# Turning the recurrence's output by 32x32 squares on VectorE in an encoder layer on one core

### Which function is being tuned?

```python
xn = _rmsnorm(x, norm_pre_w[l])
h = xn @ w_in[l]                                  # 2048 x 13312 weights
...
o_a = _neighbourhood_attention(...) * silu(na_z)
o_b = _hgrn2_bidirectional(q, f_fwd, f_bwd, i, lb)   # (T, heads, 128)
o_b = _rmsnorm(o_b, hg_norm_w) * silu(hg_z)
y = g_a * (o_a @ w_branch[l, :NA_WIDTH]) + g_b * (o_b @ w_branch[l, NA_WIDTH:])
x = x + _rmsnorm(y @ w_out[l], norm_post_w[l])
```

### What does the change do?

The two TensorE transposes per head and their semaphore go. VectorE reads the scaled output from SBUF and writes it turned into the buffer `o_sq` (now also `o_t`), in sixteen instructions of 32 partitions x 64 elements per head, written in steps of four elements; it then reads `o_t` in place of PSUM. This comes in slot 8 (in slot 7 of the tail, for the last head), between the gating of `hth` and the final multiplication. Level 0 of the recurrence uses the queries as they are, and the keys are scaled by the factor of the neighbouring step; one multiplication of 128x256 on VectorE per head goes, and a buffer shrinks by a third.

```diff
@@ dec_of
-            return q_dec[:, level, :], k_dec[:, level, :]
+            if level == 0:
+                return hq, k_dec[:, 0, :]
+            return q_dec[:, level - 1, :], k_dec[:, level, :]
@@
+        def turned_output(q, b):
+
+            src = o_h[STRIP * q:STRIP * (q + 1), STRIP * b:STRIP * (b + 1)]
+            src = bass.AP(src.tensor, src.offset, [list(src.ap[0]), [P, 2], [1, STRIP]])
+            at_col = ROWS * STRIP * (q % 2) + q // 2
+            dst = o_t[STRIP * b:STRIP * (b + 1), at_col:at_col + STRIP]
+            dst = bass.AP(dst.tensor, dst.offset, [list(dst.ap[0]), [2, 2], [ROWS, STRIP]])
             return dst, src
@@ decayed, on VectorE
-                nc.vector.tensor_tensor(sides(q_out, q_out, half), sides(hq, hq, half), sides(suf_b, pre_f, half), ALU.mult)
-                nc.vector.tensor_tensor(sides(k_out, k_out, half), sides(key_f, key_b, half),
-                                        sides(suf_f, pre_b, half), ALU.mult).then_inc(dec_ready, 1)
+                if level == 0:
+                    behind = sides(pre_f, suf_b, half, half, 0)
+                else:
+                    nc.vector.tensor_tensor(sides(q_out, q_out, half), sides(hq, hq, half), sides(suf_b, pre_f, half),
+                                            ALU.mult)
+                    behind = sides(suf_f, pre_b, half)
+                nc.vector.tensor_tensor(sides(k_out, k_out, half), sides(key_f, key_b, half), behind,
+                                        ALU.mult).then_inc(dec_ready, 1)
@@ hgrn_out, on VectorE
+                dve.wait_ge(o_scaled, g * 2 + 2)
+                for q in range(P // STRIP):
+                    for b in range(P // STRIP):
+                        ins = nc.vector.transpose(*turned_output(q, b))
+                ob_s.done(ins)
                 ob_s.settle(dve)
                 ob_s.end()
-                dve.wait_ge(o_turned, g + 1)
-                nc.vector.scalar_tensor_tensor(out=o_h, in0=ps_tr[:, T:2 * T], scalar=column(half_hgw, g), in1=hth,
+                nc.vector.scalar_tensor_tensor(out=o_h, in0=o_t, scalar=column(half_hgw, g), in1=hth,
                                                op0=ALU.mult, op1=ALU.mult).then_inc(ob_ready, 1)
@@ on TensorE
-            def turn_out(g):
-                pe.wait_ge(o_scaled, g * 2 + 2)
-                for i in range(2):
-                    c = slice(i * P, (i + 1) * P)
-                    ins = nc.tensor.matmul(by_columns(ps_tr[:, T:2 * T])[:, 2 * i:2 * i + 2, :], o_h[:, c],
-                                           block[:, 0, :].rearrange("p (r c) -> p r c", r=2), start=True, stop=True,
-                                           is_transpose=True)
-                ins.then_inc(o_turned, 1)
...
-                if s == (6 if g == NG else 7):
-                    turn_out(g - 1)
```

More of the change, by code:

```diff
@@ L141, in encoder_layer @@
             hg[:, i, :] for i in range(13))
-        q_dec = sb("q_dec", [P, 3, T])
+        q_dec = sb("q_dec", [P, 2, T])
         k_dec = sb("k_dec", [P, 3, T])
@@ L162, in encoder_layer @@
         y_sums = (o_sq, o_h)
+        o_t = o_sq
         post_w = wide[:, :, :].rearrange("p a b -> p (a b)")
@@ L228, in encoder_layer @@
         hg_out, ss_done = sem("hg_out"), sem("ss_done")
-        ms_ready, rst_ready, o_scaled, o_turned = (
-            sem("ms_ready"), sem("rst_ready"), sem("o_scaled"), sem("o_turned"))
+        ms_ready, rst_ready, o_scaled = sem("ms_ready"), sem("rst_ready"), sem("o_scaled")
         ob_ready, ob_hi, ob_lo = sem("ob_ready"), sem("ob_hi"), sem("ob_lo")
@@ L290, in turned_square @@
             dst = bass.AP(dst.tensor, dst.offset, [list(dst.ap[0]), [2 * SEEN, 2], [SEEN + SQ, halves], [1, SQ]])
+            return dst, src
+        def turned_output(q, b):
[4 more added lines that the diff above has]
+            dst = bass.AP(dst.tensor, dst.offset, [list(dst.ap[0]), [2, 2], [ROWS, STRIP]])
             return dst, src
@@ L715, in _ @@
             take_s = Steps(take_step, len(LOW_LEVELS) + 3)
-            na_s, hg_s, ob_s = Steps(na_step, 3), Steps(hg_step, 2 * 2 + 1 + 2 * (LEVELS - 1)), Steps(ob_step, 1)
+            na_s, hg_s, ob_s = Steps(na_step, 3), Steps(hg_step, 2 * 2 + 1 + 2 * (LEVELS - 1)), Steps(ob_step, 2)
             def split_lo(n, r, h):
```

### What did one profiled run look like?

How to read it: one execution, slowest core, us unless ns; L and a number is a source line. 1 busy time by engine, 2 the same in 40 slices (tenths; PEclk the granted TensorE clock), 3 DMA queues, 4 the chain that set the end, 5 groups by cost and what they waited for, 6 DMA issues and landing times.

```text
span 801.2 us, 13827 instructions
## 1 busy us (share of the span) xinstructions
PE 792.6 (99%) x5636; PEld 688.7 (86%) x5636; DVE 621.0 (78%) x1103; ACT 392.0 (49%) x666; POOL 25.6 (3%) x45
## 2 busy tenths in 40 slices
PE   9999999999999999999999999999999999999996
PEld 7888888888888888888888888888888888888885
DVE  7677658889889889889889889889875887864543
ACT  7565454544444445445445445445445555544442
POOL 5000000000000000000000000000000000000002
PEclk9999999999999999999999999999999999999999
DMA  9967497756756756757657657657667776567522
GB/s 326 395 226 218 109 245 198 209 159 184 201 159 187 197 160 192 192 160 197 187 160 202 183 161 204 178 162 197 169 167 196 219 206 178 191 242 281 174 91 106
DMA packets 239280, 155.62 MB, mean 194 GB/s; under 512 B 3952, under 2 KB 220272, under 8 KB 238576
## 3 DMA queue, kind: packets, MB, share of 16 engines
q1 hardware_dynamic: 238352, 151.05, 64.7%
q10 hardware_dynamic: 864, 3.68, 1.2%
HBM read 151.56 MB, written 2.10 MB: 192 GB/s over the span
## 4 chain that ended last, share of the span: by engine, by line
PE 96%; DMA 1%; DVE 1%; SPq 1%; ACT 1%; issue 0%; DVEq 0%; POOL 0%
PE psum L1161 47%; PE psum L1169 25%; PE psum L1391 4%; PE psum L1393 4%; PE psum L1392 4%; PE psum L1223 3%; PE psum L1225 3%; PE psum L1224 3%; DMA raw<-in_w_in 1%; PE psum L1304 1%; PE psum L1274 1%; PE psum L1252 1%; PE psum L1293 1%; SPq L374 0%; PE psum L1239 0%; PE psum L1266 0%
## 5 line engine op out<-in xcount | busy, mean ns | idle before, releaser
L722 DVE TENSOR_TENSOR w_lo<-raw,w_hi 128x1024 fp32r<-128x1024 f32 x268 | 317.4, 1220 | 67.2 <-ACT w_hi L484 67.1
L1161 PE MATMUL psum<-act_hl,w_hi 128*128 128x512 f32 x1408 | 335.9, 391 | 0.0
L1161 PEld LDWEIGHTS psum<-act_hl,w_hi 128*128 128x128 f32 x1408 | 258.8, 188 | 50.1
L484 ACT ACTIVATE w_hi<-raw 128x1024 fp32r<-128x1024 f32 x268 | 270.2, 1053 | 60.0 <-PE psum L1393 27.0
L1169 PE MATMUL psum<-act_hl,w_lo 128*128 128x256 f32 x1408 | 184.8, 284 | 0.0
L1169 PEld LDWEIGHTS psum<-act_hl,w_lo 128*128 128x128 f32 x1408 | 178.7, 191 | 5.1
L498 ACT ACTIVATE part<-psum 128x256 f32<-128x256 f32 x88 | 33.8, 384 | 231.9 <-PE psum L1169 231.9
L1161 PE MATMUL psum<-branch_hl,w_hi 128*128 128x512 f32 x256 | 61.1, 391 | 0.0
L1161 PEld LDWEIGHTS psum<-branch_hl,w_hi 128*128 128x128 f32 x256 | 47.1, 188 | 9.1
L1391 PE MATMUL psum<-w_hi,act_hl 128*128 128x512 f32 x128 | 49.8, 389 | 0.0
L1392 PE MATMUL psum<-w_lo,act_hl 128*128 128x512 f32 x128 | 49.8, 389 | 0.0
(11 more groups left out here) (134 smaller groups left out, 611.8 us busy)
## 6 DMA issues: line engine op xcount, KB each, us to landing
raw<-in_w_in SPq DMA_DIRECT2D x100, 1024.0 KB, 5.8
raw<-in_w_branch SPq DMA_DIRECT2D x16, 1024.0 KB, 6.0
raw<-in_w_out SPq DMA_DIRECT2D x16, 1024.0 KB, 5.1
raw<-in_w_in SPq DMA_DIRECT2D x8, 256.0 KB, 5.7
raw<-in_w_in SPq DMA_DIRECT2D x4, 512.0 KB, 8.7
big<-in_x_rows SPq DMA_DIRECT2D x2, 1024.0 KB, 15.1
big<-in_x_rows ACTq DMA_DIRECT2D x2, 1024.0 KB, 6.2
big<-in_x_turned SPq DMA_DIRECT2D x7, 256.0 KB, 6.9
```

The source lines that it names most:

```text
L484: nc.scalar.activation(w_hi[:, (2 * r + h) % HALVES, :], raw[:, r, 1024 * h:1024 * (h + 1)], ACT.Copy).then_inc(hi_ready, 1)
L722: nc.vector.tensor_tensor(w_lo[:, i, :], raw[:, r, 1024 * h:1024 * (h + 1)], w_hi[:, i, :].bitcast(F32), ALU.subtract).then_inc(lo_ready, 1)
L1161: nc.tensor.matmul(sums[h][:, :], w_hi[:, i, w], operand[:, k, :], start=k == 0 if whole else k % 8 == 0, stop=False, skip_group_check=True)
```

### How fast was the old version?

| what | before |
|---|---|
| median time | 802.9 us |
| profiled execution: its time, its span | 803.04 us, 801.2 us |
| busy PE (matmul) | 792.6 us (99%) |
| busy VectorE | 621.0 us (78%) |
| busy ScalarE | 392.0 us (49%) |
| chain that ended last | PE 96% |
| granted TensorE clock, mean | 0.999 |
| L767, VectorE's 32-row transposes of the attention weights | x96, 291 ns mean |
| L739, taking a tile into `hg`, mostly read in steps of four elements | x32, 568 ns mean |

### What did the forecast say?

The prediction took TensorE, busy 99% of the span, to bound the kernel. It summed -1.9 us saved, +1.0 us of group stalls and +2.2 us at the tail's end to +1.3 us: 804.2 us, range 801.6 to 808.0.

### Did it help?

The kernel now needs 1.1% more time.

The changed kernel takes 811.44 us (811.05 to 812.09), the kernel before 802.65 us beside it: 8.8 us more, ratio 1.0112, 95% interval 1.01 to 1.0124. The forecast was 804.2 us in a range of 801.6 to 808.0 us: missed, on the high side.

The account below looks back on a forecast made before the run.

Parts of the forecast that it names:

- What removing the TensorE transposes is worth: Two transposes per head taken from TensorE, which bounds the kernel: 0.24 us saved per head, 1.9 us over eight.
- That level 0's multiplication gains nothing: The multiplication removed from VectorE lies in a slot where VectorE then waits for TensorE anyway; nothing was counted.
- Which two places TensorE would wait at: The taking of tile 8 in each of seven groups, and once the last head at the end of the tail.
- The price of a transpose: Sixteen added VectorE transposes per head: 0.235 us each, 3.8 us, perhaps about 0.27 us each, 4.3 us.
- The wait per group: Tile 8 taken later in seven groups: no stall to about 0.3 us each, counted 0.15 us, 1.0 us in all.
- The wait at the end of the tail: Last head ready too late for the first branch tile: one stall of 1.8 to 2.3 us, counted as 2.2 us.
- strongest way upwards: The slow case: 0.3 us per VectorE transpose and 0.7 us of stall in each group, about 808 us.

### Why was the prediction wrong?

The main cause of the 8.8 us (802.65 to 811.44 us): sixteen short VectorE transposes per head, 4.74 us in one piece, were put ahead of two things that TensorE waits for. In seven groups they delay the taking of tile 8 (VectorE's last step on its product), and each wait costs 0.81 us, 5.7 us in all; at the end of the tail they delay the last head, which costs 4.7 us once. Against that stand 1.9 us saved. With tile 8 taken before the transposes the kernel took 806.1 us, with the last head alone put back on TensorE 806.5 us, and with both 801.05 us, 1.3 us under the kernel before.

- **What removing the TensorE transposes is worth: right.** The forecast was 0.24 us per head; the tile went from 5.80 to 5.56 us. With both waits repaired and seven heads still turned by VectorE, the kernel gained 1.3 us of the 1.7 us forecast for seven.
- **That level 0's multiplication gains nothing: right as far as the path goes.** The forecast counted nothing, as VectorE waits in that slot anyway. It does, though the wait is recorded as one for ScalarE (0.52 us), and only ScalarE's own, just before, as one for TensorE. With this part of the change alone the kernel took 803.5 against 802.6 us. TensorE's course through groups and tail was not slower; the 0.9 us isn't explained.
- **Which two places TensorE would wait at: right.** The forecast named tile 8 in seven groups and the first branch tile, and no other new wait of weight appeared.
- **The price of a transpose: too low.** The forecast took 0.235 us from the shortest form in the trace, which writes neighbouring elements, and let it rise to "about 0.27 us", a figure that no row gave: 3.8 to 4.3 us per head. With a write of every fourth element an instruction takes 0.284 us and sixteen take 4.74 us. Written contiguously they took 0.235 us and 3.97 us, and the whole kernel 804.1 us, 7.3 us less and about what was forecast for the changed one: through the two waits below, these 0.8 us per head carry most of the miss. The Trainium skill ("SBUF — State Buffer", Door 1: The DMA port swizzle) says that SBUF has lines of 16 bytes and that each access that moves to a new line pays; four float32 elements are 16 bytes, so by that rule every element written here moves to a new line, and the two runs agree with it.
- **The wait per group: the step that failed most.** The forecast had tile 8 done at 210.3 to 210.85 us, where TensorE would want it at 210.6 us, and counted 0.15 us per group, 1.0 us in all; each wait measured 0.81 us, 5.7 us in all. With so little slack, 0.4 us too little for the transposes turned "perhaps" into "every time". The handover came on top: 0.51 us of idle time in the trace makes the tile before it 0.68 us and the tile behind it 0.13 us longer. When the transposes were made 0.8 us shorter, the seven waits went.
- **The wait at the end of the tail: right in kind, half in size.** Forecast 2.2 us, measured 4.7 us. The wait is 3.1 us. From the start of the gating to the end of the low part it took 6.49 us (619.65 to 626.14 us), where 5.4 to 5.9 us were forecast: the transposes up to the product took 4.77 us, and the product, the high part on ScalarE and the low part on VectorE took 1.39 us with their gaps instead of 1.2 us. TensorE went on 0.15 us after that, which wasn't counted. The other 1.6 us is TensorE's clock, at 0.52 behind the wait, which the forecast didn't count at all. Filled with products that nothing needs, the same wait left the clock at 1.00, and the kernel took 810.1 us instead of 811.4 us.

The forecast's own strongest way upwards, 0.3 us per transpose, 0.7 us of stall in each group and about 808 us, was nearly right in the price (0.284 us each, one every 0.297 us) and still too low: each group cost 0.81 us, and at the end of the tail it had neither the whole of the wait nor the clock behind it.

### What carries over to other kernels?

Moving work from a full engine to one with idle time gains only as far as the new work delays nothing that the full engine wants. Putting it behind such handovers is the safe place: list, for the slot that it enters, every handover that follows it in that engine's order, with the time at which the consumer wants it, and treat a slack smaller than the error of the estimate as no slack. Take a duration from a row with the same access step, not only the same shape. Price a wait on a saturated TensorE above the idle time that the trace shows, here 0.81 us for 0.51 us and 4.7 us for 2.92 us, in the long one for the clock behind it. And look at the last head apart: it has no next slot to hide in, and cost 4.7 us alone where the seven others cost 5.7 us together.

### What did the runs show of the hardware?

- A VectorE transpose of 32 x 64 float32 takes 0.235 us written contiguously and 0.284 us written in steps of four elements; the form of 32 x 128, contiguous, takes 0.302 us. Twice the elements take 0.067 us more. If the time is a fixed part and a part per element, 0.235 - 0.067 = 0.168 us of the short form is fixed, an estimate from these two rows.
- A wait of 2.92 us of TensorE between full stretches was followed by a granted clock of 0.52, and one of 2.89 us by 0.53; in the profile in which the wait was 2.15 us (transposes written contiguously) the clock stayed at 1.00. In the ten runs of that kernel the mean clock was 0.995 to 0.999 and the time 803.0 to 805.4 us, so the clock may have fallen in some of them; no trace of such a run shows it.
- Twelve products that nobody reads, 2.9 us of work in such a wait, kept the granted clock at 1.00 and made the tile 1.6 us and the kernel 1.3 us shorter.
